# Latent layer of a two-block transformer kernel: first half of its norm ahead of the last adds, keys ahead of the next split, and three moves in VectorE's order

## The chip, the cores and the metric

The kernel runs as one program on one core of a Trainium2 chip. The metric is its time on the device in microseconds (us), median over runs. The engines named here are TensorE (PE; its weight loads appear as PEld), VectorE (DVE), ScalarE (ACT), GpSimd (POOL) and SyncE (SP), which issues the loads. Each works off its own instructions in the order in which they are written and waits on semaphores.

## What is computed

Two transformer blocks over 512 tokens of width 1024, in float32: a first block with banded and selected attention between two feed-forward parts, and a second block of two layers with modulated norms. The change lies in the second block, between its first and its second layer, where keys, values and queries are made through narrow latents:

```python
def shared_kv(h, c_act, kv_mod_w, kv_mod_b, kv_norm_g, wdkv, kv_lat_norm_g, wuk, wuv, wkr, cos, sin):
    hn = modulate(rms_norm_2(h, kv_norm_g), shift, scale)
    ckv = rms_norm_2(hn @ wdkv, kv_lat_norm_g)                 # 1024 -> 256
    k_nope = (ckv @ wuk)                                       # 256 -> 16 heads x 64
    v = (ckv @ wuv)
    k_rope = apply_rope(hn @ wkr, cos, sin)                    # 32 columns
...
def mla_attention(hn, wdq, q_norm_g, wuq, wqr, wo, k_nope, k_rope, v, cos, sin):
    cq = rms_norm_2(hn @ wdq, q_norm_g)                        # 1024 -> 384
    q_nope = (cq @ wuq)                                        # 384 -> 16 heads x 64
    q_rope = apply_rope((cq @ wqr), cos, sin)
    # scores, softmax, values and output projection (wo) follow
```

Ahead of it stands the feed-forward part of the first layer, `h = h + g2 * conv_ffn(...)`.

## The kernel before

Each float32 product is made of three matmuls on split operands: `x = hi + lo`, with `hi` rounded to the matmul's own format, and `hi*hi + hi*lo + lo*hi`. ScalarE makes the `hi` parts (a copy into that format) and VectorE the `lo` parts (a subtraction), for weights as for activations. Weights come in chunks. SyncE loads chunk `c` into one of two raw buffers (L340), ScalarE splits it (`next_hi`, L323), VectorE takes the lo part (`next_lo`, L327), and TensorE waits for the lo part of a chunk before it uses it. The load of a chunk waits until the lo part two chunks before it is made.

The order on each engine is written out by hand: methods `pe`, `act`, `dve`, `sp` of each stage issue that engine's instructions, and the stages are called one after the other.

`HalfNorm` is a norm that is made in two halves of 256 tokens, so that the stage behind it can begin with the first. Half 0 is transposed by TensorE (`half_pe`, L741) into four PSUM banks; from there `half_act` (L767 for gain and shift, L770 for the hi part) and `half_dve` (L777 for gain and shift of every other feature, L786 for the lo part) bring its eight features (of 128 each) into `xT_hi` and `xT_lo`. `end_act` and `end_dve` mix this with the last work of the feed-forward part ahead: `add(s)` multiplies the last product of token block `s` by its gate (L1139) and adds it to `x` (L1146); `stats_act(s)` sums its squares (L601) and takes the root (L603); `scale_dve` (L609, L611) scales the block. The four features 0 to 3 of half 0 go first, then the adds and squares of blocks 2 and 3, with features 4 to 7 in between.

`LatentLayer` then has on TensorE: the 256-wide latent (token blocks 0 and 1 on half 0, the transposes of half 1, blocks 2 and 3), the rope part of the keys, the latent's transposes, four transposes of the query's norm, eight key units (`keys`, banks 0 to 3, each of which must be emptied before its second use), four more transposes, the query latent, the values around that latent's transposes, eight rope products of the queries, and eight units of their other part (`nope`, eight banks). ScalarE and VectorE empty the banks: `k_out` and `q_out` (L1366 and L1371) for keys and queries, `hi_act` and `lo_dve` (L2563, L2569) for the latents. `rotate` (L2479, L2481, L2485) turns a rope product on VectorE, `rotated_act` and `rotated_dve` (L2490, L2507) split it. L2665 and L2672 are the split of the rope weights, L2686 and L2692 that of a second, swapped copy of the query's rope weights. In the names, `rope_c`, `k_c`, `rc[0]`, `rc[1]` are chunks; `next_hi(act, c)` and `next_lo(dve, c)` split the chunk behind `c`.

SyncE issues the layer's loads, then `rope_move` (L2502), sixteen copies of rotated query parts from SBUF to SBUF in four groups, each behind the lo part of one rotation, and only then the loads of the output weights `b_wo`. The attention's first step begins on VectorE at L1924; ahead of its second step TensorE waits until all eight query units have been emptied.

## Time and profile before

| | |
|---|---|
| median of 3 runs | 2266.49 us (2265.28 to 2269.62) |
| time of the profiled execution | 2269.2 us |
| its span, first to last instruction | 2267.7 us |
| mean granted clock of TensorE | 0.991 |
| the feed-forward part's last matmuls to the attention's first step | about 1640 to 1773 us of the span |

The profile is of one execution of its own. Times in its rows are us from the start of the span, unless marked ns. Busy times are sums over an engine's instructions; "idle before" is the time in which an engine stood still ahead of an instruction, and the releaser is the instruction that ended it, inferred from semaphores. A row with x2 or x4 merges instructions that follow each other; its time runs from the start of the first to the end of the last.

### The profile page before, as it was taken

How to read it: one execution, taken by the hardware profiler on the slowest of the kernel's cores; microseconds unless marked ns; L12 is line 12 of the kernel's file. 1: busy time of each engine (PE TensorE's matmuls, PEld its weight loads, DVE VectorE, ACT ScalarE, POOL GpSimd, SP SyncE). 2: the span in 40 equal slices, each digit the busy share in tenths (PEclk: the TensorE clock that was granted, in tenths of full speed). 3: DMA queues.
4: the chain of work that ended last, by engine and by line, in shares of the span. 5: the costliest groups of instructions: out<-in, count | busy, mean ns of one | idle time of the engine just before them, and what ended most of it. 6: DMA issues, size and time to landing. Idle time of an engine off the chain costs nothing.

```text
span 2267.7 us, 31019 instructions
## 1 busy us (share of the span) xinstructions
PE 2206.8 (97%) x11712; PEld 1829.7 (81%) x11712; DVE 1276.8 (56%) x2125; ACT 905.5 (40%) x1491; POOL 266.7 (12%) x442
## 2 busy tenths in 40 slices
PE   8999999998999999999999999999989999999998
PEld 6888887876788888888878888888878888888886
DVE  6754764556653363365356766456466756555554
ACT  4222224447642222225247543233254755432432
POOL 2200220035400020010036000000000430000000
PEclk9999999999999999999999999999999999999999
DMA  8854973331034284273321233332322112323322
GB/s 268 287 187 145 318 272 98 94 103 38 11 112 111 80 277 125 75 266 111 105 75 58 79 93 89 106 93 83 96 65 68 64 38 76 101 84 102 104 86 88
DMA packets 259508, 268.26 MB, mean 118 GB/s; under 512 B 9110, under 2 KB 202173, under 8 KB 259405
## 3 DMA queue, kind: packets, MB, share of 16 engines
q1 hardware_dynamic: 237677, 188.25, 28.0%
q0 software_dynamic: 21728, 78.63, 9.9%
q8 instruction: 66, 1.08, 0.2%
q14 instruction: 37, 0.30, 0.0%
HBM read 263.62 MB, written 12.66 MB: 122 GB/s over the span
## 4 chain that ended last, share of the span: by engine, by line
PE 84%; DVE 5%; ACT 5%; DMA 3%; issue 2%; POOL 2%; SPq 0%; DVEq 0%; POOLq 0%; ACTq 0%
PE bank L344 15%; PE bank L345 14%; PE bank L346 14%; PE bank L350 11%; PE bank L351 11%; PE bank L352 11%; PE bank L1824 2%; PE bank L1799 2%; PE bank L1775 2%; DVE w_lo L327 1%; DMA raw<-in_ffn_w_in_dram 1%; POOL probs L1982 1%; ACT probs L1860 1%; ACT w_hi L323 1%; ACT xT_hi L770 1%
## 5 line engine op out<-in xcount | busy, mean ns | idle before, releaser
L344 PE MATMUL bank<-xT_hi,w_hi 128*128 128x512 f32 (+1 forms) x1624 | 620.3, 382 | 7.6 <-DVE xT_lo L786 3.8
L346 PE MATMUL bank<-xT_hi,w_lo 128*128 128x512 f32 (+1 forms) x1624 | 618.3, 381 | 0.0
L345 PE MATMUL bank<-xT_lo,w_hi 128*128 128x512 f32 (+1 forms) x1624 | 618.3, 381 | 0.0
L327 DVE TENSOR_TENSOR w_lo<-raw,w_hi 128x2048 fp32r<-128x2048 f32 (+3 forms) x202 | 415.4, 2057 | 332.3 <-ACT w_hi L323 330.5
L323 ACT ACTIVATE w_hi<-raw 128x2048 fp32r<-128x2048 f32 (+3 forms) x202 | 347.8, 1722 | 457.1 <-PE bank L352 400.2
L344 PEld LDWEIGHTS bank<-xT_hi,w_hi 128*128 128x128 f32 x1624 | 304.6, 188 | 70.9 <-DVE xT_lo L786 4.9
L346 PEld LDWEIGHTS bank<-xT_hi,w_lo 128*128 128x128 f32 x1624 | 304.6, 188 | 59.2
L345 PEld LDWEIGHTS bank<-xT_lo,w_hi 128*128 128x128 f32 x1624 | 304.6, 188 | 58.3
L350 PE MATMUL bank<-w_hi,hid_hi 128*128 128x512 f32 x704 | 278.1, 395 | 0.0
L351 PE MATMUL bank<-w_lo,hid_hi 128*128 128x512 f32 x704 | 277.8, 395 | 0.0
L352 PE MATMUL bank<-w_hi,hid_lo 128*128 128x512 f32 x704 | 277.7, 395 | 0.0
L1982 POOL TENSOR_SCALAR probs<-probs,stat 128x256 f32<-128x256 f32 (+2 forms) x120 | 113.6, 958 | 725.0 <-DVE stat L1895 696.3
L1020 ACT ACTIVATE hid_hi<-act_u 128x512 f32 (+1 forms) x88 | 55.7, 632 | 313.9 <-DVE act_u L1092 313.9
L352 PEld LDWEIGHTS bank<-w_hi,hid_lo 128*128 128x128 f32 x704 | 132.6, 188 | 31.0
L350 PEld LDWEIGHTS bank<-w_hi,hid_hi 128*128 128x128 f32 x704 | 132.6, 188 | 30.9
L351 PEld LDWEIGHTS bank<-w_lo,hid_hi 128*128 128x128 f32 x704 | 132.7, 188 | 30.7
L1860 ACT ACTIVATE probs<-probs,small 128x512 f32<-128x512 f32 (+2 forms) x224 | 120.9, 542 | 59.9 <-DVE small L1924 59.9
L1084 DVE SCALAR_TENSOR_TENSOR act_u<-bank,cols,act_u 128x511 f32<-128x511 f32 x88 | 65.9, 749 | 93.0 <-ACT act_u L1012 87.3
L350 PE MATMUL bank<-w_hi,xT_hi 128*128 128x512 f32 (+2 forms) x288 | 102.8, 357 | 5.6 <-DVE xT_lo L786 4.7
L1012 ACT ACTIVATE act_u<-bank,cols 128x512 f32<-128x512 f32 x44 | 34.3, 779 | 176.5 <-PE bank L346 176.5
L1095 DVE TENSOR_TENSOR hid_lo<-act_u,hid_hi 128x512 f32 (+1 forms) x88 | 60.9, 692 | 75.3 <-ACT hid_hi L1020 75.3
L351 PE MATMUL bank<-w_lo,xT_hi 128*128 128x512 f32 (+2 forms) x288 | 101.3, 352 | 0.0
(318 smaller groups left out, 2783.2 us busy)
## 6 DMA issues: line engine op xcount, KB each, us to landing
raw<-in_ffn_w_in_dram SPq DMA_DIRECT2D x40, 1024.0 KB, 6.1
raw<-in_f_win_dram SPq DMA_DIRECT2D x40, 1024.0 KB, 6.0
mod_w<-in_mod_w_dram POOLq DMA_DIRECT2D x48, 512.0 KB, 5.5
mod_w_more<-in_mod_w_dram POOLq DMA_DIRECT2D x48, 512.0 KB, 5.9
raw<-in_ffn_w_out_dram SPq DMA_DIRECT2D x24, 768.0 KB, 4.5
raw<-in_f_wout_dram SPq DMA_DIRECT2D x24, 768.0 KB, 4.4
raw<-in_a_wqkv_dram SPq DMA_DIRECT2D x12, 1024.0 KB, 5.1
skewed_strips<-bias_strips POOLq DMA_DIRECT2D x32, 320.0 KB, 6.7
```

The source lines that it names most:

```text
L323: act.activation(w_hi[:, slot, :n], raw[:, slot, :n], ACT.Copy).then_inc(hi_done, 1)
L327: dve.tensor_tensor(out=w_lo[:, slot, :n], in0=raw[:, slot, :n], in1=w_hi[:, slot, :n].bitcast(f32), op=ALU.subtract).then_inc(lo_done, 1)
L344: pe.matmul(o, lhsT=w[0], rhs=xs[0], start=first, stop=False)
L345: pe.matmul(o, lhsT=w[0], rhs=xs[1], start=False, stop=False)
L346: return pe.matmul(o, lhsT=w[1], rhs=xs[0], start=False, stop=last)
L350: pe.matmul(o, lhsT=xs[0], rhs=w[0], start=first, stop=False)
L351: pe.matmul(o, lhsT=xs[0], rhs=w[1], start=False, stop=False)
L352: return pe.matmul(o, lhsT=xs[1], rhs=w[0], start=False, stop=last)
L1084: dve.scalar_tensor_tensor(out=dst[:, u, shift:], in0=bank[b][:, :SEQ - shift], scalar=w, in1=dst[:, u, shift:], op0=ALU.mult, op1=ALU.add ...
L1095: dve.tensor_tensor(out=hid[1], in0=act_u[:, u, :], in1=hid[0].bitcast(f32), op=ALU.subtract).then_inc(pair_free[u], 1)
L1860: act.activation(p, p, ACT.Exp, scale=-1.0, bias=self.least(k, i), accum_out=self.sums(k, i)).then_inc(self.e, 1)
L1982: return engine.tensor_scalar(p, p, self.inverses(k, i), None, ALU.mult)
```

## The change

Five edits, all in the order of instructions; none is added or removed. The kernel after has the same instructions on TensorE, GpSimd and SyncE in the same order.

1. `half_first` on the latent layer's key and value norm: all eight features of half 0 leave PSUM ahead of the adds, the squares and the scaling of token blocks 2 and 3.
2. `rotate` takes a function to be issued between its two products and its add; for the rope part of the keys that is `lo_dve` of the latent.
3. In the keys, the split of the chunk behind (`next_hi`, `next_lo`) moves from ahead of unit 0 to ahead of unit 4.
4. In the query's rotations the last split (`next_lo(dve, self.rc[1])`) comes behind the second rotation, not behind the third.

```diff
--- before.py
+++ after.py
@@ -716,6 +716,8 @@
 
             def __init__(self, ready, gains, shifts=None, places=((4, 5, 2, 3), (6, 7, 4, 5))):
                 super().__init__(ready, gains, shifts)
+
+                self.half_first = False
                 self.places = [[bank[b] for b in half] for half in places]
 
             def bank_of(self, t):
@@ -793,9 +795,10 @@
                 split(act)
                 if gained is not None:
                     act.wait_ge(*gained)
-                self.half_act(act, 0, range(4))
+                self.half_act(act, 0, range(KT) if self.half_first else range(4))
                 self.stats_act(act, 2)
-                self.half_act(act, 0, range(4, KT))
+                if not self.half_first:
+                    self.half_act(act, 0, range(4, KT))
                 self.stats_act(act, 3)
                 second(act)
                 self.half_act(act, 1, range(KT))
@@ -806,10 +809,11 @@
                 for s in range(2):
                     self.scale_dve(dve, s)
                 split(dve)
-                self.half_dve(dve, 0, range(4))
+                self.half_dve(dve, 0, range(KT) if self.half_first else range(4))
                 for s in range(2, TOK):
                     add(s)
-                self.half_dve(dve, 0, range(4, KT))
+                if not self.half_first:
+                    self.half_dve(dve, 0, range(4, KT))
                 for s in range(2, TOK):
                     self.scale_dve(dve, s)
                 self.half_dve(dve, 1, range(KT))
@@ -2470,7 +2474,7 @@
 
         rotated, r_hi, r_lo = Count(sem("rotated")), sem("rotated_hi"), sem("rotated_lo")
 
-        def rotate(dve, n, straight, swapped, scale, free, count):
+        def rotate(dve, n, straight, swapped, scale, free, count, between=None):
 
             if n:
                 dve.wait_ge(rotated.sem, n)
@@ -2480,6 +2484,8 @@
                                      op0=ALU.mult, op1=ALU.mult).then_inc(free[0][0], 1)
             dve.scalar_tensor_tensor(out=score[:, 3, :], in0=swapped, scalar=scale, in1=sin[:, :],
                                      op0=ALU.mult, op1=ALU.mult).then_inc(free[1][0], 1)
+            if between:
+                between(dve)
             for sem_, base in free[0:2]:
                 dve.wait_ge(sem_, base + count)
             rotated.inc(dve.tensor_tensor(out=score[:, n % 2, :], in0=score[:, 2, :], in1=score[:, 3, :], op=ALU.add))
@@ -2752,8 +2758,9 @@
                 act.wait_ge(*gained)
                 self.norm_q.evacuate_act(act, range(4))
                 rotated_act(act, 0, rope_k_hi[:, :])
-                next_hi(act, self.k_c)
                 for u in range(KT):
+                    if u == 4:
+                        next_hi(act, self.k_c)
                     self.k_out.act(act, u)
                 self.norm_q.evacuate_act(act, range(4, KT))
                 for c in self.q_lat.cs:
@@ -2781,12 +2788,12 @@
                 next_lo(dve, self.rope_c)
                 self.k_rope.wait(dve, 1)
                 dve.wait_ge(rope_done, 1)
-                rotate(dve, 0, bank[0][:, :], bank[1][:, :], 1.0, self.k_rope.free, 1)
-                self.kv_lat.lo_dve(dve)
+                rotate(dve, 0, bank[0][:, :], bank[1][:, :], 1.0, self.k_rope.free, 1, self.kv_lat.lo_dve)
                 self.norm_q.evacuate_dve(dve, range(4))
                 rotated_dve(dve, 0, rope_k_lo[:, :], rope_k_hi[:, :])
-                next_lo(dve, self.k_c)
                 for u in range(KT):
+                    if u == 4:
+                        next_lo(dve, self.k_c)
                     self.k_out.dve(dve, u)
                 self.norm_q.evacuate_dve(dve, range(4, KT))
                 for c in self.q_lat.cs:
@@ -2803,7 +2810,7 @@
                     rotate(dve, t + 1, bank[t][:, :], bank[4 + t][:, :], self.scale, self.r_free, t + 1)
                     if t:
                         rotated_dve(dve, t, rope_q_lo[t - 1], rope_q[2 * t - 2])
-                    if t == 2:
+                    if t == 1:
                         next_lo(dve, self.rc[1])
                 rotated_dve(dve, 4, rope_q_lo[3], rope_q[6])
                 for u, (c, *_) in enumerate(self.nope.units):
@@ -2866,6 +2873,7 @@
         norm_kv = ffn3.follow = modulated_half_norm(2, ffn3.x_ready, 2 * [range(4)])
         norm_q = modulated_norm(3, ffn3.x_ready, again=True, tile=lambda s: xn[:, s, :] if s < 2 else v2[s - 2],
                                 banks=[bank[4 + t % 4] for t in range(KT)])
+        norm_kv.half_first = True
         latent = LatentLayer(norm_kv, norm_q)
         row_g3 = Row("g1_1", 5, row_mid)
         out_3 = MixOut(A["b_wo_2"][0], att_latent, row_g3, q2_hi, q2_lo)
```

How the edits move VectorE's rows, at three places. The names are tensors: out<-in, then partitions x elements; x4 stands for four equal rows in sequence. The line numbers of the kernel after are higher by 2 to 7.

The first place is where the key and value norm's first half is made. VectorE before, from the first four lo parts (L786) on; L1139 and L1146 are the adds, L777 the shift of a feature:

```order
L786 TENSOR_TENSOR xT_lo<-act_g,xT_hi 128x256 x4
L1139 TENSOR_TENSOR full<-bank,row_early 128x512
L1146 TENSOR_TENSOR x<-full,x 128x512
L1139 TENSOR_TENSOR full<-bank,row_early 128x512
L1146 TENSOR_TENSOR x<-full,x 128x512
L777 TENSOR_SCALAR act_g<-bank,gain,mod_cols 128x256
L786 TENSOR_TENSOR xT_lo<-act_g,xT_hi 128x256 x2
L777 TENSOR_SCALAR act_g<-bank,gain,mod_cols 128x256
L786 TENSOR_TENSOR xT_lo<-act_g,xT_hi 128x256 x2
```

and after (L788 is the lo part, L1143 and L1150 are the adds, L779 the shift):

```order
L788 TENSOR_TENSOR xT_lo<-act_g,xT_hi 128x256 x4
L779 TENSOR_SCALAR act_g<-bank,gain,mod_cols 128x256
L788 TENSOR_TENSOR xT_lo<-act_g,xT_hi 128x256 x2
L779 TENSOR_SCALAR act_g<-bank,gain,mod_cols 128x256
L788 TENSOR_TENSOR xT_lo<-act_g,xT_hi 128x256 x2
L1143 TENSOR_TENSOR full<-bank,row_early 128x512
L1150 TENSOR_TENSOR x<-full,x 128x512
L1143 TENSOR_TENSOR full<-bank,row_early 128x512
L1150 TENSOR_TENSOR x<-full,x 128x512
```

The four rows of products and adds have moved behind the two shifts and four lo parts. ScalarE's rows there move in the same manner: its features 4 to 7 stand ahead of the squares of blocks 2 and 3.

The second place is the rotation of the keys' rope part and the keys. VectorE before, from the rotation's second product (L2481) on; L2485 is its add, L2569 makes `kv_lo`, L666 and L658 the query norm's features, L2507 the rope's lo part, L327 the lo part of the next chunk, L1371 the keys' lo parts:

```order
L2481 SCALAR_TENSOR_TENSOR score<-bank,sin 128x512
L2485 TENSOR_TENSOR score<-score 128x512
L2569 SCALAR_TENSOR_TENSOR kv_lo<-bank,cols,kv_hi 128x512 x2
L666 TENSOR_SCALAR full<-bank,gain,mod_cols 128x512
L658 TENSOR_TENSOR xT_lo<-full,xT_hi 128x512 x2
L666 TENSOR_SCALAR full<-bank,gain,mod_cols 128x512
L658 TENSOR_TENSOR xT_lo<-full,xT_hi 128x512 x2
L2507 TENSOR_TENSOR rope_k_lo<-score,rope_k_hi 128x512
L327 TENSOR_TENSOR w_lo<-raw,w_hi 128x1536
L1371 SCALAR_TENSOR_TENSOR k_lo<-bank,k_hi 128x512 x8
```

and after (L2485 is now the second product, L2491 the add, L2575 makes `kv_lo`, L1375 the keys' lo parts):

```order
L2485 SCALAR_TENSOR_TENSOR score<-bank,sin 128x512
L2575 SCALAR_TENSOR_TENSOR kv_lo<-bank,cols,kv_hi 128x512 x2
L2491 TENSOR_TENSOR score<-score 128x512
L666 TENSOR_SCALAR full<-bank,gain,mod_cols 128x512
L658 TENSOR_TENSOR xT_lo<-full,xT_hi 128x512 x2
L666 TENSOR_SCALAR full<-bank,gain,mod_cols 128x512
L658 TENSOR_TENSOR xT_lo<-full,xT_hi 128x512 x2
L2513 TENSOR_TENSOR rope_k_lo<-score,rope_k_hi 128x512
L1375 SCALAR_TENSOR_TENSOR k_lo<-bank,k_hi 128x512 x4
L327 TENSOR_TENSOR w_lo<-raw,w_hi 128x1536
L1375 SCALAR_TENSOR_TENSOR k_lo<-bank,k_hi 128x512 x4
```

`kv_lo` has moved ahead of the rotation's add, and the chunk's lo part from ahead of the first key to behind the fourth. ScalarE's split of the same chunk moves to the same place among its keys.

The third place is the query's rotations. VectorE before, from the lo part of the first rotation (L2507) on; L2479, L2481, L2485 are a rotation, L327 is the lo part of the chunk with which the last projection begins:

```order
L2507 TENSOR_TENSOR rope_q_lo_140<-score,rope_q_even 128x512
L2479 SCALAR_TENSOR_TENSOR score<-bank,cos 128x512
L2481 SCALAR_TENSOR_TENSOR score<-bank,sin 128x512
L2485 TENSOR_TENSOR score<-score 128x512
L2507 TENSOR_TENSOR rope_q_lo_140<-score,rope_q_even 128x512
L327 TENSOR_TENSOR w_lo<-raw,w_hi 128x1536
L2479 SCALAR_TENSOR_TENSOR score<-bank,cos 128x512
L2481 SCALAR_TENSOR_TENSOR score<-bank,sin 128x512
L2485 TENSOR_TENSOR score<-score 128x512
L2507 TENSOR_TENSOR rope_q_lo_141<-score,rope_q_even 128x512 x2
```

and after (L2483, L2485, L2491 are a rotation, L2513 its lo part):

```order
L2513 TENSOR_TENSOR rope_q_lo_140<-score,rope_q_even 128x512
L327 TENSOR_TENSOR w_lo<-raw,w_hi 128x1536
L2483 SCALAR_TENSOR_TENSOR score<-bank,cos 128x512
L2485 SCALAR_TENSOR_TENSOR score<-bank,sin 128x512
L2491 TENSOR_TENSOR score<-score 128x512
L2513 TENSOR_TENSOR rope_q_lo_140<-score,rope_q_even 128x512
L2483 SCALAR_TENSOR_TENSOR score<-bank,cos 128x512
L2485 SCALAR_TENSOR_TENSOR score<-bank,sin 128x512
L2491 TENSOR_TENSOR score<-score 128x512
L2513 TENSOR_TENSOR rope_q_lo_141<-score,rope_q_even 128x512 x2
```

The chunk's lo part has moved ahead of the third rotation. ScalarE's rows there stay as they are.

## Rows read from the trace of the kernel before

**Rows 1.** The page's part 1: engine, busy us, share of the span, instructions.
```profile
PE 2206.8 (97%) x11712; PEld 1829.7 (81%) x11712; DVE 1276.8 (56%) x2125; ACT 905.5 (40%) x1491; POOL 266.7 (12%) x442
```

**Rows 2.** TensorE's lines of the waits, 1650 to 1770: us in total, times, longest us.
```profile
PE bank L350 <- DVE xT_lo L786: 4.7, 5, 3.0
...
PE bank L344 <- DVE w_lo L327: 2.4, 1, 2.4
PE bank L344 <- DVE k_lo L1371: 2.3, 1, 2.3
...
PE bank L344 <- DVE kv_lo L2569: 0.9, 1, 0.9
```

**Rows 3.** Stretches: us, busy us (instructions) by engine, PEclk the granted clock, DMA share.
```profile
1655.30:1661.00 5.70, 5.70 (x27) 5.70 (x28) 3.27 (x8) 4.44 (x10) 0.00 (x0) 0.50 0.01 3
1695.40:1698.60 3.20, 3.20 (x8) 2.52 (x9) 1.72 (x3) 0.26 (x1) 0.00 (x0) 0.50 0.83 273
1753.40:1756.60 3.20, 3.20 (x9) 2.53 (x8) 2.48 (x4) 1.87 (x3) 0.00 (x0) 0.50 0.20 48
1662.20:1667.20 5.00, 3.86 (x30) 3.31 (x28) 3.08 (x8) 3.46 (x9) 0.00 (x0) 1.00 0.00 0
```

**Rows 4.** VectorE in order of time: start us, us, engine, line, operation, out<-in.
```profile
1650.91 0.68 DVE L1139 TENSOR_TENSOR full<-bank,row_early 128x512 f32<-128x512 f32 x1
...
1653.57 0.54 DVE L777 TENSOR_SCALAR act_g<-bank,gain,mod_cols 128x256 f32<-128x256 f32 x1
```

**Rows 5.** ScalarE in order of time, 1650 to 1664; idle before and releaser in brackets.
```profile
1652.35 1.06 ACT L601 ACTIVATE score<-x 128x1024 f32<-128x1024 f32 x1 [1.82 <-DVE x L1146]
...
1656.34 1.04 ACT L601 ACTIVATE score<-x 128x1024 f32<-128x1024 f32 x1
...
1657.71 2.17 ACT L2665 ACTIVATE w_hi<-raw 128x512 fp32r<-128x512 f32 x4
1663.53 0.56 ACT L767 ACTIVATE act_g<-bank,mod_cols,gain 128x256 f32<-128x256 f32 x1 [3.65 <-PE bank L741]
```

**Rows 6.** TensorE in order of time, 1655 to 1663.
```profile
1655.24 0.58 PE L350 MATMUL bank<-w_hi,xT_hi 128*128 128x256 f32 x1 [2.98 <-DVE xT_lo L786]
...
1662.24 1.91 PE L741 MATMUL bank<-ident,score 128*128 128x128 f32 x16
```

**Rows 7.** VectorE in order of time, 1685 to 1695.
```profile
1685.94 1.40 DVE L2569 SCALAR_TENSOR_TENSOR kv_lo<-bank,cols,kv_hi 128x512 fp32r<-128x512 f32 x2
...
1691.68 0.69 DVE L2507 TENSOR_TENSOR rope_k_lo<-score,rope_k_hi 128x512 fp32r<-128x512 f32 x1
...
1694.64 2.48 DVE L1371 SCALAR_TENSOR_TENSOR k_lo<-bank,k_hi 128x512 fp32r<-128x512 f32 x4
```

**Rows 8.** ScalarE in order of time, at 1684.
```profile
1684.38 1.45 ACT L2563 ACTIVATE kv_hi<-bank,zero,cols 128x512 fp32r<-128x512 f32 x2 [8.74 <-PE bank L2556]
```

**Rows 9.** VectorE in order of time, 1750 to 1774.
```profile
1750.95 1.75 DVE L327 TENSOR_TENSOR w_lo<-raw,w_hi 128x1536 fp32r<-128x1536 f32 x1
...
1754.62 0.69 DVE L2507 TENSOR_TENSOR rope_q_lo<-score,rope_q_even 128x512 fp32r<-128x512 f32 x1
...
1767.63 2.29 DVE L327 TENSOR_TENSOR w_lo<-raw,w_hi 128x2048 fp32r<-128x2048 f32 x1 [3.33 <-ACT w_hi L323]
1769.84 1.88 DVE L1371 SCALAR_TENSOR_TENSOR q_lo<-bank,q_hi 128x512 fp32r<-128x512 f32 x3
...
1773.15 0.69 DVE L1924 CUSTOM_DVE_ANT_0 probs<-bank,mask 128x512 f32<-128x512 f32 x1 [0.48 <-PE bank L1775]
```

**Rows 10.** ScalarE in order of time, 1746 to 1766.
```profile
1746.25 1.49 ACT L323 ACTIVATE w_hi<-raw 128x1536 fp32r<-128x1536 f32 x1 [3.02 <-PE bank L346]
...
1765.68 1.92 ACT L323 ACTIVATE w_hi<-raw 128x2048 fp32r<-128x2048 f32 x1 [2.10 <-DMA raw<-in_b_wo_dram]
```

**Rows 11.** TensorE in order of time, at 1771.
```profile
1771.24 0.50 PE L1775 MATMUL bank<-k_hi,q_hi 64*128 64x512 f32 x2
```

**Rows 12.** SyncE's queue in order of time, at 1760.
```profile
1760.31 10.00 SPq L340 DMA_DIRECT2D raw<-in_b_wo_dram  x3
```

## Prediction

> **What bounds the kernel now.** I read the page first: TensorE is busy 97% of the span of 2267.7 us, the next engine 56% [rows 1]. So an edit on VectorE or ScalarE pays only where TensorE stands still for them, or runs slowly afterwards. The view of waits, cut to the latent layer, names four such places: TensorE waits 3.0 us for one `xT_lo` (the longest of five waits), 2.4 us for a `w_lo`, 2.3 us for a `k_lo`, 0.9 us for a `kv_lo` [rows 2]. The view by stretches adds what the waits do not show: behind each of the three long ones TensorE has a granted clock of 0.50, the 1.2 GHz level, for some 5.7, 3.2 and 3.2 us, with 27, 8 and 9 matmuls in them [rows 3]. At the full level the same matmuls would need half of that, so the second and the third stall each cost another 1.6 us. The change aims at these four waits. I take them in order of time, then follow what is late next.
>
> **The norm's first half ahead of the adds.** VectorE now does two products and two adds from 1650.91 to 1653.57, and only then the four features left of the first half [rows 4]. ScalarE does the same: it idles 1.82 us, takes the squares at 1652.35, then goes on with the features [rows 5]. TensorE gets the fifth feature at 1655.24, that is 1.67 us after VectorE turned to it at 1653.57 [rows 4, 6]. With the order turned round VectorE turns to it at 1650.91, ScalarE is idle then, and TensorE has it by 1652.6 at the latest; its old wait began at 1655.24 - 3.0 = 1652.2. A wait of at most 0.4 us is left, and perhaps 0.5 us for the next pair of features. The 36 matmuls that stood between 1655.24 and 1662.24 [rows 6] ran mostly at 5.70/27 = 0.21 us; at the full level they need some 0.12, about 4.3 us, so they end near 1657.4, not at 1662.24.
>
> What is late next is the second half. Its adds move back by 1653.57 - 1650.91 = 2.66 us. ScalarE's squares of the third token block then start at 1652.35 + 2.66 = 1655.0. One block of squares and root takes 1657.71 - 1656.34 = 1.37 us, so the fourth starts at 1656.4, as now (1656.34), and the rope weights' split follows at 1657.8, as now (1657.71), lasting 2.17 us, to 1659.9 [rows 5]. The adds thus fill time in which ScalarE had been doing the features; nothing behind them moves by more than 0.1 us. The last root is there at 1657.8; VectorE scales the block, which I bound by the 1.06 us of ScalarE's square of the same width [rows 5]; TensorE's transposes, 1.91 us for sixteen [rows 6], need two of the last eight for ScalarE's first row: 1657.8 + 1.1 + 0.25 = 1659.2. ScalarE itself is free at 1659.9. It starts the second half now at 1663.53 after 3.65 us of waiting for TensorE [rows 5]; then at 1659.9. **Gain 3.6 us.** Bounds: 0.9 us if the whole chain on ScalarE moves back by the 2.66 us (1657.71 + 2.66 + 2.17 = 1662.5), 4.3 us if the rope split were not in the way (1663.53 - 1659.2). I take 3.6, by the rows of ScalarE itself.
>
> The clock matters here too, since small gaps remain around the transposes. In a stretch of 5.0 us with sixteen transposes and 3.86 us of busy TensorE the clock stays 1.00 [rows 3], and I take that for the new stretch. The Trainium skill (TensorE: Matmul & The Clock Gate, Part 4: PE-mode transpose) says that transposes do not count as TensorE work for the clock in the way matmuls do; by it the clock would fall around the new transposes. The stretch just named speaks against that, and by the row the sum keeps 3.6 us, by the rule some 2 us less.
>
> **`kv_lo` inside the rotation.** The two `kv_lo` instructions start at 1685.94, behind the add that ends the rotation [rows 7]. Ahead of it they can start when `kv_hi` is there: ScalarE makes the pair from 1684.38 to 1685.83 [rows 8], so the second starts about 1685.9 and, at half of 1.40 us, ends at 1686.6 rather than 1687.34 [rows 7]. The wait of 0.9 us shrinks by 0.7 us. The add moves behind them; the first VectorE row that needs its result in hi and lo parts starts at 1691.68 [rows 7], so 5 us of other work cover its delay of 1.3 us, which it would cost without them.
>
> **Keys ahead of the next split.** `k_lo` starts at 1694.64, behind the split of the next weights. The rope's lo part before it ends at 1692.37 [rows 7], so the first `k_lo` can start at 1692.3, its `k_hi` being made meanwhile: 2.3 us earlier. TensorE goes on near 1692.9 rather than 1695.4. It arrives 0.7 us earlier too, so about 0.7 us of its wait remains, as long as the 0.9 us wait of [rows 2], and both waits together give 2.4 us. With so short a wait I expect the clock to stay up, which returns 1.6 us. **Gain 4.0 us**, with 2.4 as the lower bound if the clock falls all the same. The split that moved has to be done before the query latent's matmuls; beside it TensorE has four more keys to make, 24 matmuls at half of 3.20/8 = 0.40 us, 4.8 us [rows 3], against 1.49 + 1.75 us for a split of this size on ScalarE and VectorE [rows 9, 10]. If that cover were gone it would cost up to those 3.2 us.
>
> **The last split one rotation earlier.** ScalarE has the hi part ready at 1746.25 + 1.49 = 1747.74, while VectorE takes the lo part only at 1750.95, for 1.75 us [rows 9, 10]. TensorE had stood since 1752.76 - 2.4 = 1750.4. In the new order VectorE starts at 1747.8 and is done at 1749.6, before TensorE asks. The 2.4 us and the 1.6 us of slow clock go, and TensorE's last projection ends about 4.0 us earlier: 1767.2, not 1771.2 [rows 11].
>
> But there is something behind this that is not carried along. Two rotations now stand behind the split, not one. The lo part that releases the third group of copies is the measure: it starts at 1754.62, that is 3.67 us behind the start of the split (1.7 for the split, 2.0 for one rotation) [rows 9]. With another rotation and its lo part between, 2.0 + 0.6 us, it starts at 1747.8 + 3.67 + 2.6 = 1754.05, only 0.57 us earlier. SyncE issues its rope copies behind these parts, and only then loads the output weights `b_wo`: 1760.31, 5.0 us behind the end of that lo part (1755.31) [rows 9, 12]. So the load moves only to 1759.74. ScalarE splits these weights in the middle of its eight query outputs and waits 2.10 us for the transfer, until 1765.68 [rows 10]; then until 1765.1, with the last four query outputs queued behind it. VectorE's chain from there is 1.95 us behind ScalarE's start (1767.63), then 2.29 us of split (start to start 2.21), then four `q_lo` at 0.63 each [rows 9]: 1765.1 + 1.95 + 2.21 + 4 x 0.63 = 1771.8. Only then can it begin the attention's first step, now at 1773.15 [rows 9]. **Of 4.0 us only 1.4 arrive.** TensorE meanwhile scores the first step in 1.9 us (1771.24 to 1773.15) [rows 9, 11], is done at 1769.1, and needs all query outputs before it goes on: a new wait of some 2.7 to 3.0 us. It is as long as those that brought the clock down [rows 2, 3]. At the half level a stretch of 3.2 us loses 1.6 us, of which I take 1 us to vanish in waits that the attention's start has anyway, so 0.6 us are lost. **Gain 0.8 us.** Bounds: 4.0 if the output weights stand in nobody's way, and -1.8 if a slow stretch of 6.4 us costs its half, 3.2 us, in full.
>
> **Sum.** 3.6 + 4.0 + 0.8 = 8.4 us. The profiled execution took 2269.2 us (span 2267.7), so 2260.8; it is 2.7 us above the median of the timed runs, 2266.49, from which I get **2258.1 us**. That all behind the attention's start moves along by the same amount is assumed; no row used here speaks against it.
>
> **Rivals.** (1) *The whole of the last term arrives.* If `b_wo` lands early or its split is not what VectorE waits for, the sum is 3.6 + 4.0 + 4.0 = 11.6, 2254.9 us. Against it stands ScalarE's 2.10 us wait for that very transfer [rows 10]. Chance 0.12. (2) *The slow clock moves instead of leaving.* The new wait ahead of the attention's second step costs 3.2 us in place of 0.6: 5.8 us in all, 2260.7. For it: every wait of this length here was followed by half clock [rows 2, 3]. Chance 0.13. (3) *Transposes do not hold the clock* in the second half: its last 24 matmuls at 0.21 in place of 0.12 us, 2.2 us less: 6.2, 2260.3. Against it stands the stretch at 1.00 [rows 3]. Chance 0.07. The Trainium skill's sentence named above is this rival. (4) *The adds become the bound*: the second half waits for the late adds, 0.9 for 3.6: 5.7 us, 2260.8. Against it is that ScalarE's squares come back to back. Chance 0.08. (5) *The order changes and nothing else does*: several waits reappear on ScalarE and 4 us or less remain, above 2262.5. Chance 0.07. (6) *Slower than before.* The gap of 3 us ahead of the attention's second step brings the clock down, and the attention's alternation of short matmuls and waits keeps it down. Each us at the half level loses 0.5 us, so with 9.0 us gained before it (3.6 + 4.0 + 1.4) this decides from 18 us of slow clock on; 24 us would give 3 us of loss, 2269.5. Against it: the first 8 us of that stage hold 1.00 now, and 5.7 us is the longest slow stretch of these rows [rows 3]. Chance 0.05. The forecast itself has 0.48, with 2257.3 to 2259.3 as its own range.
>
> **Numbers.** 0.2%, 4.5 us, is about what a measurement of this kernel can tell from no change; the three runs of before spread over 4.3 us. Faster by more: the forecast and rivals 1 to 4, 0.88, less 0.05 for those of rivals 2 to 4 that fall together: 0.83. Within 0.2%: 0.12. Slower: 0.05. The range from 2254.0 to 2262.5 takes in rivals 1 to 4 and leaves out 5 and 6 and a further tail.
>
> **What would show it.** In the changed kernel's profile: no wait for `xT_lo` above 0.6 us before the transposes, ScalarE's first feature of the second half right behind the rope split, and no half clock in that stretch; a `kv_lo` wait of 0.2 us and a `k_lo` wait of 0.7 us, at clock 1.00; no `w_lo` wait ahead of the query's last projection; and a new wait of about 3 us between the attention's first and second step, behind `b_wo`, with slow clock after it. I am wrong if that new wait is missing (rival 1), if the clock is down around the second half's transposes (3), or if ScalarE idles ahead of its squares for 2 us and more (4).

## The result

| | before | changed |
|---|---|---|
| median of 22 runs each | 2267.60 us (2264.85 to 2273.22) | 2261.34 us (2258.98 to 2268.17) |
| mean of these runs | 2267.97 us | 2262.66 us |
| time and span of the profiled execution | 2269.2, 2267.7 us | 2265.82, 2264.3 us |
| its mean granted clock | 0.991 | 0.989 |

The ratio of the runs is 0.9978, with a 95% interval of 0.9971 to 0.9984: some 5.0 us (3.6 to 6.6) faster, 0.22%, where 8.4 us were forecast and 2258.1 us named. The profiled execution of the changed kernel is not a typical one: with 2265.82 us it belongs to nine of its 22 runs that lie above 2263 us and, on the mean, 5.6 us above the other thirteen. What made the profiled one late is found below, and it lies ahead of the layer that was changed; for the other eight this is inferred.

### The profile page after: what moved, and what is told of

Its sections match the earlier page's. It is cut to its first block, busy times and chain, and to the rows that moved or that the text cites. A ratio compares the mean times of both kernels' runs of the same rounds, so it can differ in the third digit from the quotient of the medians.

```text
span 2264.3 us, 31019 instructions
## 1 busy us (share of the span) xinstructions
PE 2211.0 (98%) x11712; PEld 1835.0 (81%) x11712; DVE 1276.0 (56%) x2125; ACT 905.6 (40%) x1491; POOL 267.8 (12%) x442
## 4 chain that ended last, share of the span: by engine, by line
PE 86%; ACT 5%; DVE 5%; issue 1%; POOL 1%; DMA 1%; SPq 0%; DVEq 0%; ACTq 0%; POOLq 0%
PE bank L344 15%; PE bank L345 15%; PE bank L346 15%; PE bank L350 11%; PE bank L352 11%; PE bank L351 11%; PE bank L1828 2%; PE bank L1803 2%; PE bank L1779 2%; ACT probs L1864 1%; POOL probs L1986 1%; DVE w_lo L327 1%; ACT w_hi L323 1%; ACT xT_hi L772 1%; ACT act_g L769 1%
## 5 line engine op out<-in xcount | busy, mean ns | idle before, releaser
L327 DVE TENSOR_TENSOR w_lo<-raw,w_hi 128x2048 fp32r<-128x2048 f32 (+3 forms) x202 | 415.4, 2057 | 333.9 <-ACT w_hi L323 332.1
L323 ACT ACTIVATE w_hi<-raw 128x2048 fp32r<-128x2048 f32 (+3 forms) x202 | 347.8, 1722 | 458.8 <-PE bank L352 398.3
L352 PE MATMUL bank<-w_hi,xT_lo 128*128 128x512 f32 (+2 forms) x288 | 100.7, 350 | 0.0
```

The lines of the kernel that those rows point to most:

```text
L323: act.activation(w_hi[:, slot, :n], raw[:, slot, :n], ACT.Copy).then_inc(hi_done, 1)
L327: dve.tensor_tensor(out=w_lo[:, slot, :n], in0=raw[:, slot, :n], in1=w_hi[:, slot, :n].bitcast(f32), op=ALU.subtract).then_inc(lo_done, 1)
L352: return pe.matmul(o, lhsT=xs[1], rhs=w[0], start=False, stop=last)
```

## The profile after

The page's part 1 of the changed kernel (engine, busy us, share of the span, instructions), which answers to [rows 1]:

```profile
PE 2211.0 (98%) x11712; PEld 1835.0 (81%) x11712; DVE 1276.0 (56%) x2125; ACT 905.6 (40%) x1491; POOL 267.8 (12%) x442
```

TensorE was busy 4.2 us longer than before, with the same instructions. TensorE's waits in the latent layer, against [rows 2]:

```profile
PE bank L2287 <- DVE q_lo L1375: 2.9, 1, 2.9
PE bank L350 <- DVE xT_lo L788: 1.9, 3, 1.4
PE bank L743 <- DVE score L611: 0.6, 2, 0.3
PE bank L344 <- DVE k_lo L1375: 0.5, 1, 0.5
```

The waits for `kv_lo` and `w_lo` are gone, that for `k_lo` went from 2.3 to 0.5 us, and there is a new one of 2.9 us for `q_lo`, at the attention's second step. TensorE in order of time shows the places (start, us, engine, line, operation; the idle time and its releaser in brackets), against [rows 6, 11]:

```profile
1658.57 0.39 PE L350 MATMUL bank<-w_hi,xT_hi 128*128 128x256 f32 x1 [0.29 <-DVE xT_lo L788]
...
1666.67 0.39 PE L350 MATMUL bank<-w_hi,xT_hi 128*128 128x256 f32 x1 [1.36 <-DVE xT_lo L788]
...
1694.86 0.50 PE L344 MATMUL bank<-kv_hi,w_hi 128*128 128x512 f32 x1 [0.49 <-DVE k_lo L1375]
...
1770.12 1.40 PE L2287 MATMUL bank<-ident,mod_cols 128*128 128x128 f32 x8 [2.92 <-DVE q_lo L1375]
```

ScalarE in order of time, at the norm's second half and at the weights `b_wo`, against [rows 5, 10]:

```profile
1660.33 1.06 ACT L601 ACTIVATE score<-x 128x1024 f32<-128x1024 f32 x1 [1.82 <-DVE x L1150]
...
1661.72 1.04 ACT L601 ACTIVATE score<-x 128x1024 f32<-128x1024 f32 x1
...
1663.09 2.17 ACT L2671 ACTIVATE w_hi<-raw 128x512 fp32r<-128x512 f32 x4
1665.17 0.55 ACT L769 ACTIVATE act_g<-bank,mod_cols,gain 128x256 f32<-128x256 f32 x1
...
1763.18 1.92 ACT L323 ACTIVATE w_hi<-raw 128x2048 fp32r<-128x2048 f32 x1 [5.83 <-DMA raw<-in_b_wo_dram]
```

The second half (L769) now starts right behind the split of the rope weights, as forecast. All these rows are 5.25 us late from the outset: ScalarE's last split ahead of the layer (L323) starts at 1650.26 us here and at 1645.01 before. VectorE in order of time, against [rows 4, 7, 9]:

```profile
1658.89 0.68 DVE L1143 TENSOR_TENSOR full<-bank,row_early 128x512 f32<-128x512 f32 x1
...
1687.16 1.42 DVE L2575 SCALAR_TENSOR_TENSOR kv_lo<-bank,cols,kv_hi 128x512 fp32r<-128x512 f32 x2
...
1694.12 2.48 DVE L1375 SCALAR_TENSOR_TENSOR k_lo<-bank,k_hi 128x512 fp32r<-128x512 f32 x4
1696.75 1.76 DVE L327 TENSOR_TENSOR w_lo<-raw,w_hi 128x1536 fp32r<-128x1536 f32 x1 [0.15 <-ACT w_hi L323]
...
1765.13 2.29 DVE L327 TENSOR_TENSOR w_lo<-raw,w_hi 128x2048 fp32r<-128x2048 f32 x1 [6.08 <-ACT w_hi L323]
1767.34 2.47 DVE L1375 SCALAR_TENSOR_TENSOR q_lo<-bank,q_hi 128x512 fp32r<-128x512 f32 x4
1769.73 0.68 DVE L1928 CUSTOM_DVE_ANT_0 probs<-bank,mask 128x512 f32<-128x512 f32 x1
```

SyncE's load of `b_wo`, against [rows 12]:

```profile
1757.92 9.89 SPq L340 DMA_DIRECT2D raw<-in_b_wo_dram  x3
```

And stretches of the changed kernel (us; busy us and instructions of PE, PEld, DVE, ACT, POOL; granted clock, DMA share, GB/s), against [rows 3]:

```profile
1668.30:1671.60 3.30, 3.30 (x15) 3.04 (x14) 3.15 (x9) 3.12 (x11) 0.00 (x0) 0.50 0.01 2
1694.50:1697.70 3.20, 2.84 (x12) 2.36 (x13) 3.05 (x5) 2.71 (x4) 0.00 (x0) 1.00 0.00 0
1751.00:1754.00 3.00, 3.00 (x15) 2.40 (x14) 2.28 (x4) 1.66 (x3) 0.00 (x0) 1.00 0.36 87
1771.10:1774.30 3.20, 3.20 (x22) 2.74 (x21) 1.37 (x8) 2.60 (x10) 2.02 (x2) 0.53 0.27 100
506.00:510.00 4.00, 4.00 (x21) 3.88 (x22) 0.00 (x0) 0.00 (x0) 0.13 (x1) 0.50 0.00 0
```

The keys and the last projection now run at 1.00; there is half clock in the norm's second half and behind the new wait. The last row is from the first block's attention, more than 1100 us ahead of the change. The same stretch of the kernel before:

```profile
506.00:510.00 4.00, 4.00 (x48) 3.63 (x48) 1.70 (x8) 1.17 (x5) 1.36 (x3) 1.00 0.01 2
```

There TensorE did 48 matmuls in 4 us, here 21. In the changed kernel's execution the clock came back only around 514 us, before around 504, and ScalarE's rows go from 1.2 us ahead of those of before (at 480 us) to 4.2 behind (at 520). One more us is lost around 1179 us. Up to the norm ahead of the latent layer both kernels have the same instructions.

To set such differences apart, the execution is cut at four instructions that both kernels have: ScalarE's last weight split ahead of the layer (L323, 1645.01 before), VectorE's first product of the keys' rotation (L2479), ScalarE's first row of the query norm behind the last key (L636, 1703.18 before), and VectorE's first mask product of the attention (L1924). The stages between them are called **norm** (with the key and value latent), **keys** and **queries**, what follows **rest**. The expectations below call the third mark the squares of the query latent; those come 11.9 us later, and every number of the stages is taken at L636.

| us | start of norm | norm | keys | queries | rest |
|---|---|---|---|---|---|
| before, first profile | 1645.01 | 38.93 | 19.24 | 69.97 | 494.5 |
| changed, first profile | 1650.26 | 35.65 | 15.22 | 68.60 | 494.6 |

By stages the layer became 3.28 + 4.02 + 1.37 = 8.7 us shorter, nothing is given back behind it, and 5.25 us were lost ahead of it, where nothing was changed. The question for the experiments: are these 8.7 us always there, and where is the rest of the forecast?

## The experiments

Theory: the terms of the forecast are all there, and what the runs lack comes from a clock that falls differently from execution to execution. Rival: a term is smaller than one profile makes it.

**Each edit alone, and all but the fourth.** The edits are those of the diff above; `a1` has the first, `a2` the second and third, `a3` the fourth, `a4` all but the fourth:

```diff
 a4, against the changed kernel
-                    if t == 1:
+                    if t == 2:
                         next_lo(dve, self.rc[1])
```

> The kernel before with the first edit alone (the norm's first half ahead of the adds). Stages are cut at four instructions: ScalarE's last weight split ahead of the latent layer, the first product of the keys' rotation on VectorE, the first squares of the query latent on ScalarE, the attention's first mask product on VectorE. Before they take 38.93, 19.24, 69.97 us, and 494.55 us follow to the end of the span; in the changed kernel 35.65, 15.22, 68.60 and 494.57. Theory 'all of it is there': the first stage takes 35.6 us, the others as before, and the execution's total differs from this sum only by what happens ahead of the first mark (1645 us before, 1650 us in the changed kernel, at the same instructions); timed 3.3 us below before. Rival 'a term is smaller than it looks in one profile': the first stage lies above 36.5 us, or a later stage gives the gain back; timed less than 2 us below before.

> The kernel before with the second and third edit alone (kv_lo inside the rotation, keys ahead of the next split). Theory 'all of it is there': the stage from the keys' rotation to the query latent's squares takes 15.2 us for 19.24, the stages around it as before, clock 1.00 through the keys; timed 4.0 us below before. Rival 'a term is smaller': the clock falls to 0.50 in the keys in this execution and the stage takes 16.8 us; timed 2.4 us below or less.

> The kernel before with the fourth edit alone (the last split one rotation earlier). Theory 'all of it is there': the stage up to the attention's first mask product takes 68.6 us for 69.97, since VectorE waits behind b_wo; the rest of the program 494.6 us as before; timed 1.4 us below before. Rival 'the slow clock moves': the new wait of TensorE ahead of the attention's second step costs what the split gained, the rest of the program takes 496 us, timed as before.

> The changed kernel with the fourth edit undone. Theory 'all of it is there': stages of 35.65, 15.2 and 70.0 us, then 494.6; timed 7.3 us below before, 1.4 above the changed kernel. Rival 'a term is smaller': 5 us below before or less, as the changed kernel itself was timed, with the loss in one of these stages.

| us | start | norm | keys | queries | rest | median (runs) | ratio to before |
|---|---|---|---|---|---|---|---|
| a1, first edit | 1644.15 | 35.28 | 17.72 | 69.96 | 494.5 | 2266.53 (11) | 0.9997 (0.9988 to 1.0006) |
| a2, second and third | 1642.43 | 39.03 | 15.22 | 69.95 | 494.5 | 2264.12 (11) | 0.9993 (0.9983 to 1.0002) |
| a3, fourth | 1644.67 | 38.91 | 19.27 | 68.76 | 494.5 | 2267.63 (11) | 1.0009 (1.0000 to 1.0018) |
| a4, all but the fourth | 1644.30 | 35.28 | 15.23 | 69.09 | 494.5 | 2260.78 (11) | 0.9977 (0.9968 to 0.9986) |

Each edit by itself moves its own stage to what was expected, within 0.4 us, and the rest stays at 494.5 us. But the times do not follow. By the ratios `a1` is 0.7 us below before where 3.3 were expected, `a2` 1.6 where 4.0 were, `a4` 5.2 where 7.3 were, and `a3` is 2.0 us above before where 1.4 below was expected; `a1` and `a2` can't be told from before. Part of what they lack is explained below: against the shorter form in which half of the profiles of before run they would gain 2.8 and 2.5 us, where the intervals reach to 2.7 and 3.9. Why `a3` came out slower its one profile does not show. And one stage differs that `a1` does not touch: its keys take 17.72 us, not 19.24. The wait for `k_lo` is there as before, 2.2 us; the clock behind it stayed up. In `a4` the same happens behind the 2.4 us wait for `w_lo`:

```profile
PE bank L350 <- DVE xT_lo L788: 2.4, 5, 1.4
PE bank L344 <- DVE w_lo L327: 2.4, 1, 2.4
PE bank L2287 <- DVE q_lo L1375: 1.0, 1, 1.0
```

(TensorE's waits of `a4`, 1650 to 1770) and its stretch behind that wait, in which 14 matmuls fit where [rows 3] have 9:

```profile
1744.40:1747.60 3.20, 3.20 (x14) 2.63 (x15) 2.48 (x5) 1.24 (x3) 0.00 (x0) 1.00 0.25 62
```

So the queries of `a4` take 69.09 us without the fourth edit, 0.9 us less than before: there was no slow clock for the edit to remove.

**Both kernels again, unchanged.**

> The kernel before, unchanged, as a second profile of it. Theory 'the latent layer is always the same, the code ahead of it is not': the three stages of the latent layer take 38.9, 19.2, 70.0 us again (to 0.3 us), and 494.5 after it, while the start of the layer (1645.0 us in the first profile) lies 1 to 5 us elsewhere; the total follows that start. Rival 'the first profile of before was an unlucky one in the latent layer': one of the stages is 1.6 us or more shorter here, with the clock at 1.00 behind one of its waits, and the forecast's gain was read from stalls that most executions do not have.

> The changed kernel, unchanged, as a second profile. Theory 'the latent layer is always the same': 35.65, 15.2, 68.6 and 494.6 us again, with the layer's start within 2 us of 1645 if the clock recovers at 504 us in the first block's attention as it did before, and near 1650 if only at 514 us as in the first profile of this kernel. Total then 2260 or 2266 us. Rival 'lottery in the latent layer': a stage differs by 1.6 us or more.

> The kernel before, unchanged, a third profile: which of its stalls are followed by half clock. Theory 'the stalls are fixed, the clock behind them is not': waits of 3.0, 0.9, 2.3 and 2.4 us again to 0.2 us, the three stages 37.9 to 39.0, 17.7 to 19.3 and 68.4 to 70.0 us, with 0.9 to 1.6 us less where the clock stays up. Rival 'the clock falls behind each wait of more than 2 us and the second profile of before was an exception': 38.9, 19.2 and 70.0.

> The kernel before, unchanged, a fourth profile, with the expectations of the third.

> The kernel before, a fifth profile. In three of four so far all four stalls of the latent layer were followed by half clock (38.9, 19.2 and 70.0 us in the three stages; mean granted clock 0.990 or 0.991), in one the clock stayed up behind the 2.2 us wait for k_lo and was down for a shorter time behind the 3.0 us wait (38.0, 17.7, 70.0; mean clock 0.992). Theory 'most executions lose less than the first profile did': at a mean clock of 0.992 or 0.993 and a time of 2264 to 2267 us at least one of the stages is shorter by 0.9 to 1.6 us. Rival 'the latent layer is as in the first profile in nearly all executions': 38.9, 19.2, 70.0, and the fast ones among the timed runs are fast ahead of the latent layer, whose start then lies 2 to 5 us earlier than 1645.0.

> The kernel before, a sixth profile, with the expectations of the fifth.

> The kernel before, a seventh profile, with the expectations of the fifth.

> The kernel before, an eighth profile, with the expectations of the fifth.

| us | time | mean clock | start | norm | keys | queries | rest |
|---|---|---|---|---|---|---|---|
| before, first | 2269.2 | 0.991 | 1645.01 | 38.93 | 19.24 | 69.97 | 494.5 |
| b1 | 2267.98 | 0.992 | 1646.20 | 38.03 | 17.72 | 69.98 | 494.6 |
| c3 | 2269.15 | 0.990 | 1644.86 | 38.98 | 19.34 | 69.95 | 494.5 |
| c4 | 2267.88 | 0.991 | 1643.81 | 38.86 | 19.22 | 69.94 | 494.6 |
| d1 | 2267.0 | 0.992 | 1645.31 | 38.01 | 17.73 | 69.95 | 494.5 |
| d2 | 2272.96 | 0.989 | 1651.09 | 38.09 | 17.72 | 69.97 | 494.5 |
| d3 | 2273.08 | 0.989 | 1649.41 | 38.47 | 19.22 | 69.98 | 494.5 |
| d4 | 2266.56 | 0.992 | 1644.78 | 38.08 | 17.74 | 69.95 | 494.5 |
| changed, first | 2265.82 | 0.989 | 1650.26 | 35.65 | 15.22 | 68.60 | 494.6 |
| b2, changed | 2260.55 | 0.994 | 1644.99 | 35.29 | 15.24 | 68.99 | 494.5 |

The keys of before have two lengths, 19.2 and 17.7 us, four times each. The wait is the same in all eight, 2.21 to 2.28 us. TensorE's row that ends it, in `b1`:

```profile
1695.68 0.50 PE L344 MATMUL bank<-kv_hi,w_hi 128*128 128x512 f32 x1 [2.21 <-DVE k_lo L1371]
```

and in `c4`:

```profile
1694.12 0.79 PE L344 MATMUL bank<-kv_hi,w_hi 128*128 128x512 f32 x1 [2.21 <-DVE k_lo L1371]
```

The same 2.21 us, and the matmul behind it takes 0.50 us in one and 0.79 us in the other. The stretches behind this wait and behind the 3.0 us wait for `xT_lo`, in `b1`:

```profile
1656.40:1662.10 5.70, 5.67 (x33) 5.37 (x34) 3.35 (x8) 4.53 (x10) 0.00 (x0) 0.70 0.01 3
1695.70:1698.90 3.20, 3.20 (x14) 2.66 (x15) 2.41 (x4) 0.77 (x2) 0.00 (x0) 1.00 0.88 280
```

[Rows 3] have 0.50 in both. Both savings together are 2.4 us, in `b1`, `d1`, `d2` and `d4`. (The expectation of `d1` speaks of four stalls followed by half clock; it is three, as behind the 0.9 us wait for `kv_lo` the clock stayed at 1.00.) `c3` and `c4` by themselves spoke for the rival that `b1` was an exception; `d1`, `d2` and `d4` refute it.

The short form is not all gain. In each of these four profiles TensorE is at half clock once more, near 1175 to 1184 us, and ScalarE's rows lose 1.0 us there; the other four have full clock there. The stretch in `b1`, then in the first profile of before:

```profile
1175.70:1179.10 3.40, 3.40 (x25) 2.98 (x26) 2.37 (x10) 1.86 (x8) 3.36 (x5) 0.50 0.48 154
1175.70:1179.10 3.40, 3.40 (x40) 2.78 (x40) 2.49 (x12) 2.55 (x10) 3.36 (x5) 1.00 0.50 154
```

So of the 2.4 us saved in the layer some 1.4 are left in the time of the whole execution. And `d2` and `d3` start the layer 6.1 and 4.4 us later, like the changed kernel's first profile and in good part for the same reason (the clock at 506 to 510 us is 0.50 in both, and from 480 to 520 us they lose 5.3 and 5.5 us): this is no property of the change. The rival 'an unlucky profile' thus holds for the keys and part of the norm, the theory for what lies ahead. The two profiles of the changed kernel agree within 0.4 us in each stage.

How often the short form occurs can be estimated from the timed executions, though their mean clock takes in the whole program: of the 73 of before that ran beside the experiments, 43 have a mean clock of 0.992 or 0.993, as `b1`, `d1` and `d4`, and not 0.990 or 0.991 as the three profiles with all the slow stretches and an early start. Beside `a1` to `a4` it is 23 of 33; against the 125.7 us that the three stages take in the short form, the 119.6 us of `a4` are a gain of 6.1, and 5.2 us (3.2 to 7.3) were timed. Timed again, before against itself gave 1.0001 (0.9990 to 1.0013, 12 runs), the changed kernel 0.9972 (0.9961 to 0.9983; median of 12 runs 2261.38, of before 2268.03).

**What holds back the fourth edit.** SyncE issues the load of `b_wo` behind sixteen rope copies. `b3` and `c2` (the same kernel) issue it ahead of the second group of four, as soon as the lo part that the fourth edit has made early has freed the buffer; `c1` is `b3` without the fourth edit, with the load ahead of the third group, behind the lo part where that then stands; `b4` leaves the load and moves the split behind the last query output. (Left out of the diff: the two new arguments of `out_3.gemm.sp`, which name the chunks to load.)

```diff
 b3, against the changed kernel
...
-        def rope_move(sp):
+        def rope_move(sp, between):
             for t in range(4):
+                if t == 1:
+                    between(sp)
                 sp.wait_ge(r_lo, t + 2)
...
-            rope_move(sp)
-            for p in range(2):
-                out_3.gemm.sp(sp, p)
+            rope_move(sp, lambda sp: out_3.gemm.sp(sp, 0, 0, 1))
+            out_3.gemm.sp(sp, 0, 1)
+            out_3.gemm.sp(sp, 1)
 c1, against b3
-                    if t == 1:
+                    if t == 2:
                         next_lo(dve, self.rc[1])
...
-                if t == 1:
+                if t == 2:
                     between(sp)
 b4, against the changed kernel (the same for next_lo and q_out.dve)
-                    if self.nope.starts(u):
+                    if u == 0:
                         next_hi(act, c)
                     self.q_out.act(act, u)
+                next_hi(act, c)
```

> The changed kernel with the first load of b_wo ahead of SyncE's second group of rope copies (it then waits only for the lo part that the fourth edit has made early). Theory 'b_wo holds back the rest of the fourth edit': ScalarE's 5.8 us wait and TensorE's new 2.9 us wait go, the attention starts 2.6 us earlier, near 66.0 us behind the query latent's squares for 68.60; 2.5 us below the changed kernel. Rival 'the rope copies become late': they wait behind the load of 1 MB, TensorE waits for them ahead of the attention, and the stage keeps 68.6 us or more.

> The kernel with the early load of b_wo, unchanged, once more for its time: 2257.7 us in the lower group of its runs and 2263 in the upper, if it has one like the others. In the profile the attention starts 82.4 us behind the first product of the keys' rotation (before 89.2, the changed kernel 83.8 and 84.2), since no wait of the latent layer can bring the clock down behind the keys.

> The kernel with the early load of b_wo, with the fourth edit undone (and the load behind the lo part where that then stands, ahead of the third group of copies). It tells what the fourth edit is worth once b_wo is not in the way. Theory 'b_wo held back the fourth edit': TensorE's 2.4 us wait for w_lo is back, and the attention starts 2.4 us later than with the early load if the clock stays at 1.00 behind the wait, 4.0 us later if it falls to 0.50; timed 2 to 4 us above the early load's 2257.7. Rival 'the early load does it alone': at most 1 us above.

> The changed kernel with the split of b_wo's first chunk behind all eight query outputs, not behind the fourth. Theory 'b_wo holds back the rest of the fourth edit': the query outputs go on without it, TensorE's 2.9 us wait goes, and the split (1.9 us on ScalarE, 2.3 us on VectorE) falls into the attention's first step, where it delays the first mask product if it lands before it: between 0 and 2.6 us below the changed kernel, 1.0 as the middle. Rival: the split delays the attention's first softmax by its full 2.3 us, 0 to 1 us above the changed kernel.

| us | start | norm | keys | queries | rest | median (runs) | ratio to before |
|---|---|---|---|---|---|---|---|
| b3, load early | 1644.34 | 35.30 | 15.24 | 66.03 | 494.5 | 2257.70 (5) | 0.9950 (0.9937 to 0.9963) |
| c2, the same | 1645.29 | 35.28 | 15.23 | 66.06 | 494.5 | 2257.87 (5) | 0.9952 (0.9937 to 0.9967) |
| c1, split back | 1649.73 | 35.62 | 15.22 | 68.51 | 494.5 | 2261.84 (12) | 0.9968 (0.9959 to 0.9978) |
| b4, split last | 1645.05 | 35.28 | 15.26 | 68.89 | 495.6 | 2260.58 (5) | 0.9963 (0.9951 to 0.9976) |

In `b3` SyncE issues the first load of `b_wo` at 1741.23, and ScalarE finds it in place, with no idle time ahead of the split:

```profile
1741.23 0.48 SPq L340 DMA_DIRECT2D raw<-in_b_wo_dram  x1
...
1750.96 1.91 ACT L323 ACTIVATE w_hi<-raw 128x2048 fp32r<-128x2048 f32 x1
```

and VectorE's first mask product comes when TensorE has its scores:

```profile
1752.90 2.29 DVE L327 TENSOR_TENSOR w_lo<-raw,w_hi 128x2048 fp32r<-128x2048 f32 x1
...
1760.91 0.69 DVE L1928 CUSTOM_DVE_ANT_0 probs<-bank,mask 128x512 f32<-128x512 f32 x1 [0.48 <-PE bank L1779]
```

The queries take 66.05 us: 2.6 us less than in the changed kernel's first profile, as expected, 2.9 less than in its second, and 3.9 less than before. (The 82.4 us named for `c2` were a slip in addition; 15.23 + 66.06 = 81.3 us.) The copies did not become late: no wait of TensorE for them shows. Without the fourth edit, `c1`, TensorE waits again for `w_lo`,

```profile
1750.18 0.50 PE L344 MATMUL bank<-lat_hi,w_hi 128*128 128x512 f32 x1 [2.40 <-DVE w_lo L327]
```

and the queries are 2.46 us longer: with `b_wo` out of the way the fourth edit is worth that wait, even with the clock at full speed behind it. The kernel of `b3` and `c2` beats both others, before by 10.3 us and the changed kernel by 3.7 (2261.38, timed beside it); the stages account for 2.9 of these, and none of its ten runs lies in an upper group, which may be luck. `b4` moves the wait only: TensorE waits 3.1 us for VectorE in the attention's first steps,

```profile
PE bank L1779 <- DVE small L1928: 3.1, 1, 3.1
```

with half clock from 1765 to 1772 us, and the rest becomes 1.1 us longer. By stages that is what the rival of `b4` said (0 to 1 us lost), not the theory (0 to 2.6 us gained); by time, 0.8 us below the changed kernel with five runs, it is not to be told from it.

## Why the prediction was off

**The first half of the norm: right in its own execution.** ScalarE's first row of the second half comes 5.25 - 1.64 = 3.61 us earlier (1663.53 and 1665.17 against the stage's start), with 3.6 forecast, right behind the rope split; 0.29 us of wait is left ahead of the transposes, under the 0.4 us named. The stage as a whole gained 3.28 us in this execution and 3.64 in `b2`. The difference is the half clock from 1668 to 1671 us. So rival 3, with its sign of a clock that is down around the transposes, came about in this execution, and cost 0.4 us, not 2.2: in this stretch ScalarE and VectorE are busy 3.12 and 3.15 of 3.3 us and set the pace, so slower matmuls have room. The Trainium skill's rule on transposes (TensorE: Matmul & The Clock Gate, Part 4: PE-mode transpose) is not decided by this: the same transposes were followed by half clock in three executions (changed, `b3`, `c1`) and by 1.00 in five (`a1`, `a4`, `b2`, `b4`, `c2`).

**`kv_lo` and the keys: right against the first profile of before, too large on the mean.** 4.02 us against 4.0, but 2.5 us against the four profiles with short keys; the wait for `k_lo` is 0.5 us against 0.7, the clock 1.00, and the moved split hidden (VectorE waits 0.15 us for it).

**The last split: the chain was right, the worth of the edit was not.** The `w_lo` wait went, and SyncE's load, ScalarE's wait (5.83 us) and the attention's start moved as worked out: the load comes at 1757.92, where the forecast 1759.74, less the 7.6 us of the first two gains and plus the 5.25 us of late start, gives 1757.4. In this execution 1.37 us of 4.0 arrive (0.98 in `b2`), 1.4 forecast, and the new wait is 2.92 us (3.3 in `b2`) against 2.7 to 3.0. The 0.6 us for slow clock behind it were not lost: the rest takes 494.6 us with that slow clock (changed) and 494.5 without it (`b2`, after a wait of 3.3 us). Beside the other edits, however, the fourth is worth only 69.09 - 68.99 to 69.09 - 68.60, 0.1 to 0.5 us, since in `a4` the clock stays up behind the `w_lo` wait, and `b_wo` is what the attention waits for either way. `a4` and the changed kernel are not to be told apart by time (ratios to before of 0.9977 and 0.9978). That `b_wo` is the brake, `b3` and `c1` show.

**The step that failed is the last one of the sum:** "it is 2.7 us above the median of the timed runs, 2266.49, from which I get 2258.1 us". It took the 8.4 us, which hold for one profiled execution of before, from the median of others, as if every execution had the same half clock behind its stalls. Part of the slow clock is missing in four of eight executions, 1.5 us behind `k_lo` and 0.9 us behind `xT_lo`, and there the change has nothing to return. The 1.6 us that the keys' term was to get back from the clock is thus not there in every execution. By terms, over the eight profiles of before and the two of the changed kernel, the norm gained 3.0 us for 3.6 forecast, the keys 3.3 for 4.0, the queries 1.2 for 0.8: 7.4 us for 8.4 (126.9 to 119.5 us on the means).

The 2.7 us by which the profiled execution lay above the median of three runs are for the most part of two kinds. By an estimate from the eight profiles some 1.4 us are the net worth of the short form, that is, slow clock that the change takes away in any case, and these were counted twice. Some 1.1 us are chance in three runs: 22 runs of before have a median of 2267.6, not 2266.49. Taken from its own execution the sum gave 2260.8 us, which the same sentence states, and `b2`, whose layer starts at the same time as in that execution (1644.99 and 1645.01), took 2260.55. That the median of 22 runs, 2261.34, lies as near to 2260.8 is in part luck, as it mixes the two groups.

Of the 3.2 us between 2258.1 and 2261.34, 1.1 lie in the base and about 1.0 in 7.4 for 8.4. The last 1.1 us fit the uneven draw at 504 to 514 us, which the prediction had not seen: nine of 22 runs of the changed kernel lie in its upper group, and two of 22 of before lie above 2270.5 us. By an estimate on the means that is worth 7/22 x 5.6 = 1.8 us, and 7.4 - 1.8 = 5.6, where the means differ by 5.3. Beside the experiments it was 14 of 73 for before and, above 2263 us, 3 of 12 for the changed kernel, so the share differs from series to series. That these runs are upper for that reason was seen only in the profiled ones (changed, `c1`, `d2`, `d3`). For the others it is inferred and stays open: five of the nine have a mean clock of 0.989 like the profiled one, but four have 0.991, as do three of the thirteen lower ones.

**The other rivals.** Rival 1 (all of the last term arrives, 11.6 us) needed the load early: in `b3` the three stages became 128.14 - 116.57 = 11.6 us shorter. Rival 2 failed, the slow clock behind the new wait cost at most 0.1 us. Rival 4 failed: ScalarE idles 1.82 us ahead of its first square, as before, and then runs back to back. Rival 5 failed by the stages, which became 8.7 and 8.6 us shorter than in the first profile. Rival 6 failed, the rest of the program takes as long as before.

## What to carry to other kernels

In this kernel a stall's wait was the same to 0.1 us in each execution of before, the slow clock behind it was not: price the two apart, and look at several profiles before the clock's share is taken from a median. To compare two profiles, cut them at instructions that both have and compare stages; a total mixes in what the clock did elsewhere. And when an edit makes something ready earlier, read what stands in the load queue behind it: here one reordered load released the 2.6 to 2.9 us that an edit had made ready and a queue had kept.

## What the runs showed of the hardware

Waits of TensorE of the same length are followed by half clock in some executions of one unchanged kernel and not in others: 2.21 to 2.28 us for `k_lo` in five of ten profiles, with the length of the wait deciding nothing. The wait of 3.0 us for `xT_lo` was followed by half clock in 10 of 10, but not for as long in each: the mean of the 5.7 us behind it is 0.50 in the first profile and 0.70 in `b1`. That of 2.40 us for `w_lo` was in all eight of before, in `a1` and `a2`, and in neither of `a4` and `c1`, so there it may be the kernel and not the execution that decides; 2.9 to 3.3 us for `q_lo` in two of three; 0.5 us in none of eight. The Trainium skill (TensorE: Matmul & The Clock Gate, Part 1: The HAM clock gate) tells that the watch over the array is free-running, not reset by the kernel, and that the slow stretch at a kernel's start varies from run to run for that reason. The eight profiles show such variation in the middle of a kernel; that a free-running watch is its cause no run here shows.

What the clock does at different places is not independent: the four profiles of before with short keys and a shorter slow stretch in the norm are the four with half clock near 1175 to 1184 us.

Half clock costs only where TensorE sets the pace: 1.5 us for some 3.2 us behind `k_lo`, at most 0.4 in the norm's second half, at most 0.1 at the attention's start of the changed kernel. One place, 502 to 514 us, where TensorE goes from 0.50 back to 1.00 either by 506 us or only at about 514, moved the whole program by 5.3 to 5.5 us in four of 18 profiles; that is as much as the change was worth.
